# Two transformer blocks on one core: loads, copies and a group norm handed to other engines, and tighter orders

## The diff under test

In the first stage one filler matmul goes, `proj1` waits for four sigmoids instead of six and is spread differently among the level products, `proj2` starts in the other bank without waiting for all of `proj1`, and the squares of q and k move from GpSimd to ScalarE. The load of the SSM's B and C moves from ScalarE's queue, during the experts, to SyncE's, behind the first unit of the second block; the GpSimd operations on it move from ahead of the tables to behind them. Of RWKV's eight turned pieces, ScalarE copies the odd ones, and the first products wait for three of each engine's four. The group norm runs by token tile, and that of the first tile sits inside the scan, in chunks 2 and 3. The second attention waits for the last gate copies only ahead of its last bank.

```diff
@@ norm_turned, tensor
-                keep_busy(pe, bank(6), 512)
                 keep_busy(pe, bank(6), 256)
@@ project, tensor
-                finished = 0
+                finished, drains = release
...
+                    if j == 1:
+                        for sem, n_done in second_after:
+                            pe.wait_ge(*count(sem, n_done))
...
-                pe.wait_ge(*count(tag + "_product", len(jobs)))
-                pe.sem_inc(inc("units_used"), 1)
+                if drains:
+                    pe.wait_ge(*count(tag + "_product", len(jobs)))
+                    pe.sem_inc(inc("units_used"), 1)
...
-        proj1 = project("p1", ..., after=[("hg_sigmoids", 6)], places=(3,), **by_scalar)
+        proj1 = project("p1", ..., after=[("hg_sigmoids", 4)], places=(3,), release=(0, False), **by_scalar)
-        proj2 = project("p2", ..., after=[*proj1.done, ("hg_low", 1)], places=(3, 2), **by_scalar)
+        proj2 = project("p2", ..., after=[("hg_low", 1)], places=(2, 3), second_after=proj1.done, release=(1, True), **by_scalar)
@@ attention_by_pairs
-            def gpsimd(pool):
-                pool.wait_ge(*count("p1_out0", 4))
-                for t in range(NT):
-                    pool.tensor_tensor(sq...[:, t], qk[:, t], qk[:, t], ALU.mult).then_inc(inc(tag + "_squares"), 1)
...
                 for j in range(4):
+                    if j == 3:
+                        for sem, n in last_bank_free:
+                            pe.wait_ge(*count(sem, n))
...
             def exps(act):
                 if norm:
+                    act.wait_ge(*count("p1_out0", 4))
+                    for t in range(NT):
+                        act.activation(sq...[:, t], qk[:, t], ACT.Square).then_inc(inc(tag + "_squares"), 1)
+                    yield
@@ ssm_tables and ssm
-            def scalar(act):
-                act.wait_ge(*count("units_used", U_E1 + GIVEN_UP))
-                act.wait_ge(*count("r_gated_turned", 4))
-                act.dma_start(bc_sb, D["ssm_bc"]).then_inc(inc("ssm_bc_loaded"), 16)
+            def load_bc(sp):      # called in load_block2, behind load_in_halves(sp, U_B2, unit)
+                sp.wait_ge(*count("units_used", U_E1 + GIVEN_UP))
+                sp.wait_ge(*count("r_gated_turned", 4))
+                sp.dma_start(bc_sb, D["ssm_bc"]).then_inc(inc("ssm_bc_loaded"), 16)
...
             def tensor(pe):
-                pe.wait_ge(*count("ssm_tables", 1))
+                pe.wait_ge(*count("ssm_inputs", 1))
...
+            def inputs(pool):     # these stood ahead of the tables
+                pool.wait_ge(*count("ssm_bc_loaded", 16))
...
+                mul(r3(bb_re), r3(b_re), cre)
+                mul(r3(t3), r3(b_im), cim)
+                step(pool.tensor_tensor(bb_re, bb_re, t3, ALU.subtract))
+                mul(r3(bb_im), r3(b_im), cre)
+                mul(r3(t3), r3(b_re), cim)
+                step(pool.tensor_tensor(bb_im, bb_im, t3, ALU.add))
+                step(pool.tensor_scalar(b_re, c_re, -1.0, None, ALU.mult))
+                step(pool.tensor_scalar(b_im, c_im, -1.0, None, ALU.mult))
+                pool.sem_inc(inc("ssm_inputs"), 1)
@@ rwkv, scalar
+                for j in range(1, 8, 2):
+                    act.wait_ge(*count("rw_turned", j + 1))
+                    for out, src in turned_pieces(j):
+                        last = act.activation(out, src, ACT.Copy)
+                    last.then_inc(inc("rw_T1"), 1)
+                yield
...
+                    if c == 3:
+                        norm_root(act, 0)
+                        act.activation(unread, ident[:, 0:1], ACT.Sigmoid)
...
-                act.wait_ge(*count("rw_gn_ms", 1))
-                act.activation(sd, ms, ACT.Sqrt).then_inc(inc("rw_gn_sd"), 1)
+                norm_root(act, 1)
@@ rwkv, tensor
-                pe.wait_ge(*count("rw_T", 8))
                 for j in range(10):
+                    if j in (0, 4):
+                        for lane in ("rw_T", "rw_T1"):
+                            pe.wait_ge(*count(lane, 4 if j else 3))
@@ rwkv, vector
-                for j in range(8):
+                for j in range(0, 8, 2):
                     dve.wait_ge(*count("rw_turned", j + 1))
...
+                    for out, src in turned_pieces(j):
+                        last = dve.tensor_copy(out, src)
                     last.then_inc(inc("rw_T"), 1)
...
+                def centre(t):     # mean, difference, squares, variance and v x bonus, of tile t alone
...
+                def normalise(t):  # root's reciprocal, weight, bias, bonus and gate, of tile t alone
...
                     last.then_inc(inc("rw_x"), 1)
+                    if c == 2:
+                        centre(0)
+                    if c == 3:
+                        normalise(0)
                     dve.wait_ge(*count("rw_s", c + 1))
...
-                dve.wait_ge(*count("rw_y", NCH))
-                ...                # the same thirteen operations over both tiles
+                centre(1)
+                normalise(1)
@@ attention2
-            banks_free=[("rw_y", NCH), *proj_gates_tail.done], ...
+            banks_free=[("rw_y", NCH)], last_bank_free=proj_gates_tail.done, ...
@@ orders
-            take_turns(pe, "pppp" + "llp" * 8, p=proj1.parts[0], l=level_products)
+            take_turns(pe, "pp" + "llp" * 7 + "pll" + "pp", p=proj1.parts[0], l=level_products)
-            take_turns(pe, "aaaa" + "hh" + "ta" + "ta" + "ta" + "ta" + "tt" + ...
+            take_turns(pe, "aaaaa" + "hh" + "ta" + "ta" + "ta" + "t" + "tt" + ...
-            take_turns(act, "k" + "cc" + "k" + "c" + "kk" + "c" + "k" + "c" + "k" + "t" + "c", ...
+            take_turns(act, "kckckkcctcktc", ...
-            take_turns(act, "gr" + "gr" + "rr" + "gggg" + "rg" + ...
+            take_turns(act, "gr" + "gr" + "rr" + "gggrg" + "rg" + ...
```

More of the change, by code:

```diff
@@ L492, in gchain, with project @@
             return the_chain["g"]
-        def project(tag, lhs, ready, jobs, lanes=2, v_copy=None, a_copy=None, after=(), places=(0, 1, 2, 3), by_k=None):
+        def project(tag, lhs, ready, jobs, lanes=2, v_copy=None, a_copy=None, after=(), places=(0, 1, 2, 3), by_k=None, second_after=(), release=(0, True)):
             n_places = len(places)
@@ L562, in two_blocks, with attention_by_pairs @@
         jobs = [(3 + u, "tok", t, 512, KD, qkv[:, t, 512 * u:512 * u + 512]) for u in range(3) for t in range(NT)]
-        proj1 = project("p1", hT, ("n1_T", KD // 2), jobs, after=[("hg_sigmoids", 6)], places=(3,), **by_scalar)
-        def attention_by_pairs(tag, src, inputs_done, out, mask, norm, qkT=None, banks_free=(), out_banks=(7, 7), second_free=(),
+        proj1 = project("p1", hT, ("n1_T", KD // 2), jobs, after=[("hg_sigmoids", 4)], places=(3,), release=(0, False), **by_scalar)
+        def attention_by_pairs(tag, src, inputs_done, out, mask, norm, qkT=None, banks_free=(), last_bank_free=(), out_banks=(7, 7), second_free=(),
                                score_rows=None):
@@ L615, in prepare @@
                 yield
-            def gpsimd(pool):
-                pool.wait_ge(*count("p1_out0", 4))
-                for t in range(NT):
-                    pool.tensor_tensor(sq.rearrange("p (t c) -> p t c", t=NT)[:, t], qk[:, t], qk[:, t], ALU.mult)\
-                        .then_inc(inc(tag + "_squares"), 1)
             def tensor(pe):
@@ L773, in exps @@
                 if norm:
+                    act.wait_ge(*count("p1_out0", 4))
+                    for t in range(NT):
+                        act.activation(sq.rearrange("p (t c) -> p t c", t=NT)[:, t], qk[:, t], ACT.Square)\
+                           .then_inc(inc(tag + "_squares"), 1)
+                    yield
                     act.wait_ge(*count(tag + "_ms", 1))
@@ L820, in attention_by_pairs @@
                 cols.release(tag + "pT")
-            return in_parts(tensor, vector, exps, gpsimd=gpsimd)
+            return in_parts(tensor, vector, exps)
         dist = const("dist").rearrange("p (t s) -> p t s", t=NT)
@@ L829, in two_blocks @@
         jobs = [(6 + u, "tok", t, 512, KD, ig[:, t, 512 * u:512 * u + 512]) for u in range(2) for t in range(NT)]
-        proj2 = project("p2", hT, ("n1_T", KD // 2), jobs, after=[*proj1.done, ("hg_low", 1)], places=(3, 2), **by_scalar)
+        proj2 = project("p2", hT, ("n1_T", KD // 2), jobs, after=[("hg_low", 1)], places=(2, 3), second_after=proj1.done, release=(1, True), **by_scalar)
         def hgrn():
@@ L1565, in scalar @@
                         copy_alone(act)
-                    if e == GIVEN_UP // 6:
-                        ssm_tab.scalar(act)
                     if ends_group(e):
@@ L1683, in gpsimd @@
                 pool.wait_ge(*count("r_gated_turned", 4))
-                pool.wait_ge(*count("ssm_bc_loaded", 16))
                 mul = lambda o, a, b: step(pool.tensor_tensor(o, a, b, ALU.mult))
[L1686 to L1697, removed]
                 step(pool.memset(cos3[:, :, 0:1], 1.0))
```

(63 more changed lines are left out.)

## The program it belongs to

```python
def first_block(x, ...):      # RMS norm, heads and HGRN, expert-choice MoE of 16 experts
    ...
def rwkv7_mixer(...):
    ...                       # scan over time, y
    # group norm of y per head, then:
    y = y * ln_w.astype(f32) + ln_b.astype(f32)
    bonus = jnp.sum(rh * kh * r_k.astype(f32), -1, keepdims=True) * vh
    return (y + bonus.reshape(Bsz, L, D_RWKV)) * g

def s5_mixer(u, a_re, a_im, b_re, b_im, ...):
    ...
    bb_re = coef_re[..., None] * b_re - coef_im[..., None] * b_im
    bb_im = coef_re[..., None] * b_im + coef_im[..., None] * b_re
    bu_re = jnp.einsum('blgh,gph->blgp', ug, bb_re)
    ...

def reference(x, ...):
    x = first_block(x, ...)
    return second_block(x, ...)
```

## The kernel as it stood

| | before |
|---|---|
| median of 3 runs | 1246.1 us (1244.03 to 1247.77) |
| profiled execution, its time | 1246.55 us |
| its span | 1244.6 us |
| TensorE matmul busy | 1101.6 us (89%) |
| VectorE busy | 411.5 us (33%) |
| ScalarE busy | 208.2 us (17%) |
| GpSimd busy | 128.1 us (10%) |
| mean DMA rate | 304 GB/s |
| chain that ended last | TensorE 66%, DMA 28%, VectorE 3%, ScalarE 1% |

### Its profile

How to read it: one execution, slowest core, us unless ns; L and a number is a source line. 1 busy time by engine, 2 the same in 40 slices (tenths; PEclk the granted TensorE clock), 3 DMA queues, 4 the chain that set the end, 5 groups by cost and what they waited for, 6 DMA issues and landing times.

```text
span 1244.6 us, 20111 instructions
## 1 busy us (share of the span) xinstructions
PE 1101.6 (89%) x8970; PEld 620.3 (50%) x8970; DVE 411.5 (33%) x819; ACT 208.2 (17%) x438; POOL 128.1 (10%) x150
## 2 busy tenths in 40 slices
PE   9999999987766766767799999999999999999996
PEld 7644546442222222222265546888877655454542
DVE  5356744011000100100125976664267343111103
ACT  3221423000000000000000012301133022222311
POOL 0010000010000796000002650000000000000000
PEclk9999999999788888887899999999999999999999
DMA  9423748999999999999993366320336588999995
GB/s 346 155 72 133 303 186 376 429 426 428 427 427 427 428 427 428 427 428 426 428 399 128 124 198 236 135 70 3 137 136 271 224 309 340 422 428 424 424 422 194
DMA packets 60975, 378.07 MB, mean 304 GB/s; under 512 B 5843, under 2 KB 9299, under 8 KB 39127
## 3 DMA queue, kind: packets, MB, share of 16 engines
q1 hardware_dynamic: 59400, 369.65, 73.2%
q10 hardware_dynamic: 1486, 7.09, 1.8%
HBM read 374.11 MB, written 1.05 MB: 301 GB/s over the span
## 4 chain that ended last, share of the span: by engine, by line
PE 66%; DMA 28%; DVE 3%; ACT 1%; issue 1%; SPq 0%; DVEq 0%
DMA arena<-in_w_expert_up 22%; PE psum L523 12%; PE psum L526 10%; PE psum L3084 4%; PE psum L1506 4%; PE psum L895 3%; PE psum L2448 3%; PE psum L2695 3%; DMA arena<-in_w_expert_gate 3%; PE psum L3119 3%; DMA arena<-in_expert_w_in 2%; PE psum L2544 2%; PE psum L1150 2%; PE psum L1539 2%; PE psum L3074 2%; PE psum L2174 1%
## 5 line engine op out<-in xcount | busy, mean ns | idle before, releaser
L1506 PE MATMUL psum<-arena 128*32 128x256 f32 x2048 | 150.2, 444 | 83.5 <-DMA arena<-in_w_expert_up 50.4
L523 PE MATMUL psum<-arena 128*128 128x512 f32 x352 | 157.4, 598 | 3.3 <-ACT arena L561 1.6
L1506 PEld LDWEIGHTS psum<-arena 128*32 128x32 f32 x2048 | 70.5, 124 | 163.2 <-DMA arena<-in_w_expert_up 66.1
L1539 PE MATMUL psum<-arena 128*32 128x512 f32 x480 | 117.5, 641 | 15.0 <-DMA arena<-in_w_expert_down 10.1
L526 PE MATMUL psum<-arena 128*128 128x256 f32 x544 | 123.2, 382 | 1.0 <-ACT arena L1987 1.0
L526 PEld LDWEIGHTS psum<-arena 128*128 128x128 f32 x544 | 101.4, 189 | 17.9 <-issue 2.6
L523 PEld LDWEIGHTS psum<-arena 128*128 128x128 f32 x352 | 64.9, 190 | 81.8 <-issue 81.5
L1575 DVE TENSOR_TENSOR arena<-arena,psum 128x256 f32<-128x256 f32 x16 | 6.8, 422 | 207.1 <-ACT arena L1556 207.1
L1539 PEld LDWEIGHTS psum<-arena 128*32 128x32 f32 x480 | 29.6, 117 | 91.4 <-issue 66.2
L3084 PE MATMUL psum<-arena 128*32 128x512 f32 (+2 forms) x544 | 63.6, 593 | 0.0
L1685 POOL TENSOR_TENSOR arena<-arena 128x16 f32<-128x16 f32 (+6 forms) x64 | 43.7, 682 | 153.0 <-DMA arena<-in_ssm_bc 148.1
(11 more groups left out here) (513 smaller groups left out, 1332.9 us busy)
## 6 DMA issues: line engine op xcount, KB each, us to landing
arena<-in_w_expert_gate SPq DMA_DIRECT2D x32, 2048.0 KB, 25.2
arena<-in_w_expert_up SPq DMA_DIRECT2D x32, 2048.0 KB, 26.3
arena<-in_w_expert_down SPq DMA_DIRECT2D x31, 2048.0 KB, 24.7
arena<-in_expert_w_in SPq DMA_DIRECT2D x25, 2048.0 KB, 15.4
arena<-in_w_in SPq DMA_DIRECT2D x19, 2048.0 KB, 8.3
arena<-in_expert_w_down SPq DMA_DIRECT2D x29, 1024.0 KB, 16.3
arena<-in_expert_w_in SPq DMA_DIRECT2D x14, 1024.0 KB, 16.2
arena<-in_w_out SPq DMA_DIRECT2D x4, 2048.0 KB, 8.0
```

The lines of the kernel that those rows point to most:

```text
L523: mm = pe.matmul(o, lhs[:, k, sub * P:(sub + 1) * P], w[:, k, :], start=(k == 0), stop=(k == kt - 1))
L1506: mm = pe.matmul(ps[32 * c:32 * c + 32], xin[:, e, k], w[:, j, 256 * n:256 * n + 256], start=(k == 0), stop=(k == KD - 1))
L1539: mm = pe.matmul(y_ps[at:at + 32, 512 * n:512 * n + 512], hid_T4[:, j, half], w[:, j, 512 * n:512 * n + 512], start=(half == 0 and j == 0) ...
```

## Expected

Three stages with different limits: TensorE nearly always busy first, expert weights at full DMA in the middle, exposed VectorE waits in the second block. 3.5 + 2.5 + 3 = 9 us takes 1246.1 to 1237 us, range 1231 to 1242.5 us.

## Timing with the edit

The kernel now needs 1.2% less time.

The kernel after the change takes 1230.22 us (median of 4 runs, 1229.29 to 1230.99), the one before 1246.12 us (median of 4, 1244.03 to 1247.77). The ratio is 0.9875, with a 95% interval of 0.9861 to 0.9890. Run again beside other kernels, the new kernel took 1231.23 us (median of three undisturbed executions; a fourth was disturbed and is left out). (ScalarE's new order in the first stage, shortened by a letter in the diff above, is "kckkckkcctcktc".)

What follows compares the result with a forecast made beforehand.

Steps and rivals of the forecast that it cites:

- The table load: Expert stretch with DMA full: moving the 1.05 MB SSM load behind the last expert weights gives back 2.5 us.
- The fear on the other side: Before the SSM transposes: TensorE waits out eight GpSimd operations (9 us); with 3 us from an attention order change, 1249 us.
- The second block: Waits before RWKV products (1.7 us) and turned result (1.8 us): split copies and early first-tile norm take about 3 us.
- half of the group norm: RWKV scan in the second block: VectorE's gaps look long enough to take in half of the group norm.
- The first stage: First block's projections and attention: looser semaphores, spread order and second bank attack 5.4 us of ScalarE waits, counted 3.5 us.
- The give-back that was feared: First-stage attention: VectorE and ScalarE bind in places, squares now load ScalarE, so 3.5 us counted of 5.4 us.

## Review

### Why the prediction came out too high

The time was forecast at 1237 us and measured at 1230.2 us. The change made the kernel 15.9 us faster because it took time from four places on TensorE's path: the first stage, the table load during the experts, and in the second block RWKV's copies and its group norm. The step that failed is the price of the last two. They were counted at 3 us and gave 6.7 to 8.1 us by the traces: 2.2 us up to the products, 2.6 us at the group norm, 1.6 us of low clock behind the copies, and 1.7 us of low clock behind the group norm in one of the two traces of the kernel before, with up to 0.3 us elsewhere in the chain.

*The table load (counted: 2.5 us).* Right in mechanism and size. The load of 1.05 MB ran while DMA was full at 427 GB/s and delayed expert weights. With the load alone put back, the experts took 428.6 us rather than 426.4 us, 2.3 us more. The fear on the other side, that GpSimd's eight operations on the loaded tables would hold TensorE, did not come true. They took 10.3 us behind the landing at 638.1 us, somewhat more than the 9 us feared. GpSimd's timeline of the new kernel has the last of them, and TensorE's has the transposes that need it:

```profile
646.88 1.49 POOL L1936 TENSOR_SCALAR arena<-arena 128x512 f32<-128x512 f32 x1
```

```profile
653.66 1.04 PE L1828 MATMUL psum<-arena 128*128 128x128 f32 x8
```

GpSimd is done at 648.4 us, 5.3 us ahead of TensorE at 653.7 us.

*The second block (counted: 3 us out of waits of 1.7 us before the RWKV products and 1.8 us before the turned result).* This step failed. It took the idle time that the table of waits puts in front of one instruction for all that a late engine costs. Three things were missing:

- Time lost inside a group. With all copies on VectorE the turned pieces themselves ran slower (4.09 us, not 3.65 us), so the stretch up to the products took 5.83 us rather than 3.58 us: 2.25 us, not the listed 1.7 us.
- Order. With the group norm alone put back over both tiles behind the scan, TensorE waited 2.5 us in front of the turned result, and from the scan to the output projection it took 106.11 us rather than 103.55 us: 2.6 us. The kernel before showed only 1.8 us there because it had already waited 1.0 us for a gate copy ahead of the second attention, a wait that the change takes away too.
- The clock, counted at nothing. Behind the wait for the copies TensorE's granted clock fell to 0.50, and 122 product matmuls took 5.85 us in place of 4.26 us. That is 1.6 us that no table of waits shows. It came in both traces of the kernel before; a second such stretch, behind the group norm, in one of them. With filler matmuls in both waits the old kernel kept its clock through the RWKV chain and the merge in the one trace taken, and ran 2.2 us faster by the medians (0.4 to 2.7 us by the interval of the ratio). The Trainium skill, in "TensorE: Matmul & The Clock Gate", Part 1, says that a hardware monitor sets the clock by how busy TensorE has recently been, and that its phase varies from run to run; the traces fit both, since the fall stands behind waits of 1.7 to 1.8 us, and came behind one of them twice and behind the other once.

Why the new kernel with its copies put back on VectorE had the same 1.74 us wait and kept its clock is open.

The scan did take in half of the group norm, as counted. Yet behind the scan VectorE still took 11.8 us for the other half, where the whole norm had taken 14.5 us. VectorE's timeline of the new kernel (in brackets the idle time before and what ended it):

```profile
907.10 0.68 DVE L2415 TENSOR_TENSOR arena<-arena 128x512 f32<-128x512 f32 x1
911.90 0.20 DVE L2421 RECIPROCAL arena<-arena 128x8 f32<-128x8 f32 x1 [4.12 <-ACT arena L2076]
```

The second tile's root sits on ScalarE behind a gate copy that TensorE finishes at 909.4 us, so VectorE idles 4.1 us. This costs nothing here, since the list of waits shows TensorE waiting no more for the turned result.

*The first stage (counted: 3.5 us out of 5.4 us of waits for ScalarE).* The mechanism was right and the size low. With the whole first stage put back the kernel took 1236.7 us, 5.5 us over the new one, and the experts started 4.1 us later; the first traces of the two kernels had 6.2 us, since the new kernel's first trace lacked a stop of 1.2 to 1.8 us that every other trace of its order shows. Two terms were not in the sum. Two more waits, of 0.9 us for VectorE and 0.8 us for a copy, went with the change and came back when the stage was put back. And a filler matmul went: TensorE ended the gate projections at 51.55 us rather than 52.48 us in the first traces, but with the stage put back they began within 0.1 us of the new kernel's second trace, so its worth, 0.1 to 0.9 us, stays open. The give-back that was feared is there: the second trace has three new waits of 0.8 to 0.9 us in the attention, for VectorE and ScalarE. The stage was put back only as a whole, so the shares of its parts are not shown.

Against the 1231.23 us that the new kernel took when it was measured again, the four parts put back one by one cost 5.5, 2.8, 4.9 and 4.1 us (first stage, load, copies, group norm), 17.3 us together, near the 15.9 us measured. These sums are rough: the profiled execution with the copies put back lost 3.5 us among the experts, which the copies do not touch.

### What to carry to other kernels

A table of waits is not a price: measure the stretch from one matmul to the same matmul in both kernels, since waits hide in stretched groups and move when their neighbours do. Where TensorE idles for a microsecond or two, look at the granted clock behind the gap; here two filler matmuls into a free bank in each of two waits of 1.7 and 1.8 us took about 2 us off, with the waits' causes left in place. A load that nobody needs soon cost about its bytes divided by the full rate inside a DMA-bound stretch (2.3 us measured, 2.5 us worked out), and next to nothing behind it: the stretch from the experts to the RWKV chain got no longer.

### What was not expected of the hardware

The same wait of 1.74 us before the same 122 matmuls was followed by the low clock in both traces of the kernel before and not in the kernel with only the copies put back: the clock's answer to a gap depends on more than the gap. The low clock also struck near the end of the experts, at 612 to 618 us and at 618 to 620 us, in two kernels whose edits lie elsewhere, and their experts took 3.5 and 1.3 us longer. And in five of the six traces that have the new first-stage order and no part of it put back, TensorE stopped for 1.2 to 1.8 us among the first level products with nothing released just then; no trace of the old order has it, and what it is remains open.
